# First modulations turned on TensorE, and the sample's latents computed ahead of the past keys

**Profiler page.** One profiled execution on the slowest core, in us unless ns is written; L12 is line 12 of the kernel. 1 busy time (PEld: TensorE's weight loads), 2 busy tenths in 40 slices (PEclk: granted clock), 3 DMA queues, 4 the chain that ended last, 5 costly groups with the idle time before them and its releaser, 6 DMA issues.

```text
span 3906.2 us, 31780 instructions
## 1 busy us (share of the span) xinstructions
PE 2607.1 (67%) x9649; PEld 953.5 (24%) x9649; DVE 2332.3 (60%) x5876; ACT 525.9 (13%) x1288; POOL 2249.5 (58%) x2374
## 2 busy tenths in 40 slices
PE   6778683665555465756456676765656787777799
PEld 2344450231222111212122232222213221111122
DVE  2237688895776457655764566786567567744410
ACT  2234320111110101120111011011101100000000
POOL 1111336657666656665665556456665677777766
PEclk8889875887777785678667878877868899999999
DMA  8945988999999999999999999999999999999999
GB/s 339 322 155 165 316 258 316 386 335 405 402 402 404 415 416 393 398 411 410 405 406 354 403 394 404 401 397 399 414 414 412 393 415 415 415 415 415 415 402 373
DMA packets 482008, 1475.82 MB, mean 378 GB/s; under 512 B 59008, under 2 KB 135344, under 8 KB 481168
## 3 DMA queue, kind: packets, MB, share of 16 engines
q0 software_dynamic: 347792, 1268.25, 82.5%
q1 hardware_dynamic: 108464, 193.49, 13.4%
q10 hardware_dynamic: 25584, 12.06, 1.1%
HBM read 1448.97 MB, written 26.21 MB: 378 GB/s over the span
## 4 chain that ended last, share of the span: by engine, by line
DMA 40%; PE 18%; POOL 17%; DVE 14%; issue 9%; ACT 2%; SPq 1%; ACTq 0%; DVEq 0%; POOLq 0%
DMA A<-in_uv,A 38%; PE P L1008 9%; POOL A L2068 8%; POOL A L2088 8%; DVE A L1889 7%; PE P L916 1%; PE P L726 1%; PE P L950 1%; PE P L663 1%; PE P L745 1%; DVE A L1775 1%; DVE A L1778 1%; PE P L878 1%; SPq L399 1%; DVE A L1777 1%
## 5 line engine op out<-in xcount | busy, mean ns | idle before, releaser
L1008 PE MATMUL P<-A 128*32 128x512 f32 x4608 | 1318.9, 812 | 990.5 <-DMA A<-in_uv,A 965.9
L1889 DVE CUSTOM_DVE_ANT_0 A<-P,A 128x1024 f32<-128x1024 f32 x1052 | 1281.7, 1224 | 1005.3 <-DMA A<-in_uv,A 997.0
L2068 POOL DMA_INDIRECT A<-in_uv,A x1152 | 1112.0, 965 | 727.1 <-DVE A L1889 476.1
L2088 POOL DMA_INDIRECT A<-in_uv,A x1152 | 1091.9, 948 | 570.1 <-issue 300.9
L1008 PEld LDWEIGHTS P<-A 128*32 128x32 f32 x4608 | 269.0, 133 | 1841.2 <-issue 1423.3
L1027 PE MATMUL P<-A 128*128 128x512 f32 (+1 forms) x480 | 235.5, 632 | 28.5 <-DMA A<-in_w_kv 18.6
L878 PE MATMUL P<-A 128*128 128x128 f32 (+2 forms) x832 | 153.9, 320 | 66.0 <-DVE A L1738 65.2
L916 PE MATMUL P<-A 128*128 128x512 f32 (+1 forms) x320 | 163.6, 650 | 15.1 <-DMA A<-in_w_oB 8.0
L865 PE MATMUL P<-A 96*64 96x320 f32 (+9 forms) x320 | 149.9, 566 | 24.1 <-DMA A<-kBp_scratch 11.7
L892 PE MATMUL P<-A 128*64 128x128 f32 (+2 forms) x832 | 137.0, 301 | 36.7 <-ACT A L1371 36.6
L878 PEld LDWEIGHTS P<-A 128*128 128x128 f32 (+2 forms) x832 | 121.6, 213 | 132.5 <-DVE A L1738 85.0
(11 more groups left out here) (190 smaller groups left out, 2166.9 us busy)
## 6 DMA issues: line engine op xcount, KB each, us to landing
A<-in_ada_w POOLq DMA_DIRECT2D x28, 2048.0 KB, 9.9
A<-in_w_kv SPq DMA_DIRECT2D x80, 512.0 KB, 8.5
A<-in_uv,A POOLq DMA_INDIRECT x2304, 10.1
A<-in_w_oA SPq DMA_DIRECT2D x40, 512.0 KB, 6.9
A<-in_w_q SPq DMA_DIRECT2D x40, 512.0 KB, 8.0
A<-in_w_oB SPq DMA_DIRECT2D x40, 512.0 KB, 9.3
A<-in_p_w_q SPq DMA_DIRECT2D x2, 4096.0 KB, 17.0
A<-in_p_w_q SPq DMA_DIRECT2D x8, 512.0 KB, 4.7
```

Of the source, the lines that this page charges most:

```text
L1008: ins = pe.matmul(Y[32 * j:32 * j + 32, b, :], spread[:, w:w + STRIDE], row[:, 512 * b:512 * b + 512], start=(m == 0), stop=(m == STRIDE - ...
L1889: dve.tensor_tensor_reduce(u_slot[b], row, u_slot[b], 1.0, 0.0, ALU.mult, ALU.add, dots[u % 2][:, j:j + 1]).then_inc(sem("dots_done"), 1)
L2068: pool.indirect_dma_start(u_slot[b], None, table, bass.IndirectOffsetOnAxis(ap=expert[u % 2][:, j:j + 1], axis=0)).then_inc(sem(u_gathered ...
L2088: pool.indirect_dma_start(row, None, table, bass.IndirectOffsetOnAxis(ap=expertT[u % 3][:, n:n + 1], axis=0)).then_inc(sem(name), 16)
```

**Starting point.**

- time, median of 3 runs: 3911.13 us (3910.61 to 3913.79)
- profiled execution: 3907.96 us, span 3906.2 us
- busy: PE, DVE, POOL, ACT: 67%, 60%, 58%, 13% of the span
- DMA, mean over the span: 378 GB/s
- largest item of the chain that ended last: DMA A<-in_uv,A, 38%
- PE busy in 0 to 20, 20 to 40, 40 to 60, 60 to 80, 80 to 100, 100 to 120 us: 4.92, 13.56, 13.47, 15.38, 20.00, 11.67 us
- GB/s in the same stretches: 289, 415, 401, 261, 337, 275

**Task.**

```python
mod = silu(c) @ ada_w[layer] + ada_b[layer]            # 2 vectors c; ada_w is 1024 x 6144 in each layer
sh_m, sc_m, g_m, sh_f, sc_f, g_f = split(mod, 6)
h = rmsnorm(x, norm_mix_w) * (1 + sc_m) + sh_m
proj = h @ w_in                                        # 1024 x 672
c_q, c_kv, k_r = rmsnorm(proj[:, :384]), rmsnorm(proj[:, 384:640]), proj[:, 640:]
ckv_all, kr_all = concat([past_ckv, c_kv]), concat([past_kr, k_r])
q = c_q @ w_uq                                         # 16 heads of 96
k_nope, v = split(ckv_all @ w_ukv)                     # 16 heads of 64 + 64
q, k = rope(rmsnorm(q)), rope(rmsnorm([k_nope, kr_all]))
x = x + g_m * (softmax(q k^T * scale + mask) v) @ w_o
# then the expert mixer: top 16 of 16384 experts for each of 8 heads, gathered rows of u and v
...
```

**Change tried.** Group 0's modulations stay on the chip: sixteen small matmuls with columns of the identity turn them into PSUM, and VectorE copies them to their place. A fourth slot (in the space of the prompt's x) lets the first four pieces be requested at once. The sample's latents (new step S) and the turn (new step M) come ahead of A; the loads on SyncE's queue are put in another order, and those of prompt x, iota and masks come last. The same renaming and reordering of steps as on TensorE is made on ScalarE and VectorE.

```diff
 LATE = EARLY + 2
-RAMP = ["ll" + "AAAlAAlAAA" + "BBBBlBBlBB" + "lClClClClCl", "aal" * 8 + "aaaaa", "ssssLssLL",
+RAMP = ["lllSlMS" + "AAASAAAAA" + "BBlBBBlBBBl" + "ClClClClCl", "aal" * 8 + "aaaaa", "ssssLssLL",
         "ccpccpl" * 4 + "e" + "ccpccpl" * 3 + "cpcpl" + "cp" * 5 + "e" + "cp" * 3,
...
         ada_w = [A[:, at:at + 4096].rearrange("p (q n) -> p q n", q=4) for at in (25920, 39712, 35616, 22560, 26656)]
+        ada_w.append(X[:, 0:4096].rearrange("p (q n) -> p q n", q=4))
         csT = cs[:, :].rearrange("p (c s) -> p c s", c=C)
...
-        uses = parts("keys", 0, 2) + parts("values", 0, 2) + parts("keysT", 0, 4) + parts("keys", 1, 2)
-        uses += [("xn", 0, 0), ("values", 1, 0), ("xn", 0, 1), ("values", 1, 1)] + parts("lat", 0, 2)
-        uses += parts("latT", 0, 2) + parts("keysT", 1, 4) + parts("q", 0, 4) + parts("keys", 2, 2) + parts("values", 2, 2)
-        uses += parts("qT", 0, 4) + parts("keysT", 2, 4)
+        uses = parts("xn", 0, 2) + parts("lat", 0, 2) + parts("keys", 0, 2) + parts("values", 0, 2) + parts("latT", 0, 2)
+        uses += parts("keysT", 0, 4) + parts("keys", 1, 2) + parts("values", 1, 2) + parts("keysT", 1, 4)
+        uses += parts("q", 0, 4) + parts("keys", 2, 2) + parts("values", 2, 2) + parts("qT", 0, 4) + parts("keysT", 2, 4)
         sample_uses = len(uses)
...
+        slots_of_pieces = [0, 1, 2, 5, 0, 1, 2, 0, 1] + [1 + q % 2 for q in range(9, 4 * LATE)] + [3 + q % 2 for q in range(4 * LATE, 4 * ADA_GROUPS)]
+        def piece_before(p):
+            return max((q for q in range(p) if slots_of_pieces[q] == slots_of_pieces[p]), default=-1)
         def piece_slot(p):
-            slots = [q % 3 if q < 9 else 1 + (q + 1) % 2 if q < 4 * LATE else 3 + q % 2 for q in range(p + 1)]
+            slots = slots_of_pieces[:p + 1]
             return ada_w[slots[p]], f"ada_w{slots[p]}_loaded", 16 * slots.count(slots[p])
...
-            def pass_mods(lo, hi, name):
-                sp.wait_ge(sem("mods_summed"), hi)
-                for q in range(4):
-                    load(mod_rows(lo, hi, q), mods_of(lo, hi)[32 * q:32 * q + 2, :].rearrange("s (g n) -> s g n", n=ADA_BLOCK), f"{name}_stored")
-                sp.wait_ge(sem(f"{name}_stored"), 16 * 4)
-                for s in range(2):
-                    load(modTv[:, s, 2 * lo:2 * hi, :], mod_dram[s, 2 * lo:2 * hi, :].rearrange("j (p c) -> p j c", c=C), f"{name}_loaded")
             load(cT[:, 0:2 * C].rearrange("p (s c) -> p s c", s=2), a["c"].rearrange("s (p c) -> p s c", c=C), "c_loaded")
             sp.wait_ge(sem("cleared"), 4)
             biases_of_mods(0, 1, "biases_loaded")
-            load(ident[:, :], a["ident"], "const_loaded")
+            load(ident[:, :], a["ident"], "ident_loaded")
             load(xt[PT][0:DEC, :], a["xs"], "xs_loaded")
+            load(normv, a["norms"].rearrange("n (p c) -> p n c", c=C), "const_loaded")
+            load(qkw[:, :], a["qkw"].partition_broadcast(128), "const_loaded")
+            load(head_gain[0:NOPE, :], a["qkw"].rearrange("(x e) -> e x", x=2)[0:NOPE, :], "const_loaded", allow_slow_non_contiguous=True)
+            load(rope[:, :], a["rope"], "const_loaded")
+            load(rows_r[:, :], a["lora"].partition_broadcast(128), "const_loaded")
+            load(w_in, a["w_in"].rearrange("(p c) n -> p c n", c=C), "w_in_loaded")
             load(pastT, a["past_ckvT"].rearrange("(c p) n -> p c n", c=2), "past_lat_loaded")
             load(past_kr, a["past_kr"].rearrange("(b p) n -> p b n", b=2), "past_lat_loaded")
             load(w_ukv, a["w_ukv"].rearrange("(c p) n -> p c n", c=2), "w_ukv_loaded")
-            load(rope[:, :], a["rope"], "const_loaded")
-            load(qkw[:, :], a["qkw"].partition_broadcast(128), "const_loaded")
-            load(head_gain[0:NOPE, :], a["qkw"].rearrange("(x e) -> e x", x=2)[0:NOPE, :], "const_loaded", allow_slow_non_contiguous=True)
-            load(normv, a["norms"].rearrange("n (p c) -> p n c", c=C), "const_loaded")
-            load(iota[:, :], a["iota"], "const_loaded")
-            load(masks[:, :], a["masks"], "const_loaded")
-            load(rows_r[:, :], a["lora"].partition_broadcast(128), "const_loaded")
-            load(w_in, a["w_in"].rearrange("(p c) n -> p c n", c=C), "w_in_loaded")
             load(w_uq, a["w_uq"].rearrange("(c p) n -> p c n", c=3), "w_uq_loaded")
-            pass_mods(0, 1, "mods0")
+            sp.wait_ge(sem("ada_used"), 4)
+            sp.wait_ge(sem("mods_summed"), 1)
             biases_of_mods(1, EARLY, "biases_loaded")
             biases_of_mods(EARLY, LATE, "biases_loaded")
             for t in range(PT):
                 load(xt[t], a["xp"][rows_of(t), :], "x_loaded")
+            load(iota[:, :], a["iota"], "x_loaded")
+            load(masks[:, :], a["masks"], "x_loaded")
...
                     g, h = p // 4, p % 4
-                    if h == 0 and g >= 2:
+                    if h == 0 and g == 1:
+                        pe.wait_ge(sem("mix_gains_ready"), 1)
+                    elif h == 0 and g >= 2:
                         pe.wait_ge(sem("mods_summed"), g - 1)
...
                 if i == 0:
-                    pe.wait_ge(sem("const_loaded"), 16 * 8)
+                    pe.wait_ge(sem("ident_loaded"), 16)
                 pe.wait_ge(sem("xn_ready"), norm_at["mix0", t] + 1)
...
                 yield
-                if n == 0:
-                    pe.wait_ge(sem("const_loaded"), 16 * 8)
                 turn_keys(n)
...
-            def latents_of_first_tile():
-                turn_rows(1, 0)
-                turn_rows(1, 1)
-                yield
-                multiply_latents(1, 0)
-                multiply_latents(1, 1)
-                yield
-                turn_latents(1, 0)
-                turn_latents(1, 1)
+            def latents_of_tile(i):
+                turn_rows(i, 0)
+                turn_rows(i, 1)
+                yield
+                multiply_latents(i, 0)
+                multiply_latents(i, 1)
+                yield
+                turn_latents(i, 0)
+                turn_latents(i, 1)
+                yield
+            def turn_first_mods():
+                pe.wait_ge(sem("mods_summed"), 1)
+                for c in range(C):
+                    for q in range(2):
+                        rows = ident[:, :].rearrange("p (j n) -> p j n", j=2)[:, :, 32 * q:32 * q + 2]
+                        ins = pe.matmul(P[64 * q:64 * q + 64, 7, 4 * c:4 * c + 4], first_mods[:, c:ADA_BLOCK:C], rows,
+                                        start=True, stop=True, skip_group_check=True)
+                ins.then_inc(sem("mods_turned"), 1)
                 yield
...
                 if i:
-                    act.wait_ge(sem("x_loaded"), 16 * PT)
+                    act.wait_ge(sem("x_loaded"), 16 * (PT + 2))
...
                 now, ahead = n - 2, n - 1
-                new = 0 <= ahead < TILES
+                new = 1 <= ahead < TILES
                 if new:
...
-            def gains(kinds, name, turns=1):
-                dve.wait_ge(sem(name), 16 * 2 * turns)
+            def gains(kinds, name=None, turns=1):
+                if name:
+                    dve.wait_ge(sem(name), 16 * 2 * turns)
                 for kind in kinds:
...
-            dve.wait_ge(sem("const_loaded"), 16 * 8)
-            step(dve.memset(head_gain[NOPE:QK, :], 1.0))
-            dve.tensor_scalar(head_gain[0:NOPE, 0:1], head_gain[0:NOPE, 0:1], float(QK) ** -0.5, None, ALU.mult).then_inc(sem("head_gain_ready"), 1)
-            step(dve.tensor_scalar(qkw[:, 0:QK], qkw[:, 0:QK], float(QK) ** -0.5, None, ALU.mult))
+            def place_first_mods():
+                dve.wait_ge(sem("mods_turned"), 1)
+                step(dve.tensor_copy(modTv[:, :, 0:2, :], P[:, 7, 0:4 * C].rearrange("p (c j s) -> p s j c", j=2, s=2)))
+                dve.wait_ge(sem("const_loaded"), 16 * 5)
+                gains(("mix0",)).then_inc(sem("mix_gains_ready"), 1)
+                step(dve.memset(head_gain[NOPE:QK, :], 1.0))
+                dve.tensor_scalar(head_gain[0:NOPE, 0:1], head_gain[0:NOPE, 0:1], float(QK) ** -0.5, None, ALU.mult).then_inc(sem("head_gain_ready"), 1)
+                step(dve.tensor_scalar(qkw[:, 0:QK], qkw[:, 0:QK], float(QK) ** -0.5, None, ALU.mult))
+                yield
             def project(n):
                 now, ahead = n - 2, n - 1
-                new = 0 <= ahead < TILES
+                new = 1 <= ahead < TILES
                 if new:
                     divide("mix0", ORDER[ahead])
                 if now >= 2:
                     norm_queries(now - 1)
                 yield
-                if new:
-                    if ahead == 0:
-                        gains(("mix0",), "mods0_loaded").then_inc(sem("mix_gains_ready"), 1)
                 sum_key_squares(n)
...
-            def latents_of_first_tile():
-                divide("mix0", ORDER[1])
-                yield
-                norm_latents(1)
+            def latents_of_tile(i):
```

(27 more changed lines are left out.)

**After the run.** New time over old: 1.0015, so close to no change.

The changed kernel took 3913.85 us (median of 33 runs, 3906.2 to 3920.91), against 3908.3 us for the kernel before in runs beside it (34 runs). The ratio is 1.0015 with a 95% interval of 1.001 to 1.0021, so the kernel became slower by some 5.9 us (3.9 to 8.2, the interval times 3908.3). Single executions of one kernel spread over 14 us, so the two profiled spans (3906.2 and 3907.6 us) say little about the whole, and the stretch in which the change acts is read on the timeline.

What follows compares the result with a forecast made beforehand. In the first 120 us a chain of short steps between TensorE, ScalarE and VectorE was taken as the bound, no engine being full. Most of 22 us saved goes on moved work: 3911 - 6 = 3905 us, range 3892 to 3915.

Steps and rivals of the forecast that it cites:

- the sum of what stands behind the latents: Before the first attention: latents end at 54 us, two key blocks bring 81, and the queries' store starts at about 100.
- The trip through DRAM goes away, and the gains come 22 us sooner: Ahead of the sample's latents: dropping the 18.7 us DRAM path has the gains ready near 40 us, some 22 us sooner.
- Four pieces in flight bring the sum forward: In the opening conditioning: with four pieces in flight, the modulations' sum itself comes at about 34 us.
- Two key blocks of 12.5 us each, and 2 us of multiply, behind the latents: Behind the latents: two past-key blocks in series, sharing one buffer, 54 + 2 + 2 x 12.5 = 81 us.
- Step C gets shorter by a piece and by earlier landings, so the queries' store starts near 100 us: Before the first attention: one 1.92 us piece fewer and earlier landings; store at about 100 us instead of 105.
- The end of this stretch counts in full later: After the first 120 us: conditioning pieces on GpSimd's queue await the first keys, so all later stages follow; 6 us gained.
- The strongest way to the other side: Start: pieces and input weights land near 45 us, wait unfilled; first attention about 8 us later, 3919 us; slower chance 0.16.

**Why the prediction was wrong.**

The forecast was 6 us faster, and 5.9 us slower came. That 3913.85 us still lies within 3892 to 3915 is luck: the range reached past the time of the kernel before, and that kernel measured 3908.3 us in the runs beside it. The forecast started from 3911.13, and 5.9 us above that is outside the range.

The main cause of the measured outcome is that no block of past keys is worked on any more while the weights land: both blocks stand behind the sample's latents in program order, and took 32.9 us there. Before, the first block ran while the conditioning and input weights were still landing, and the second was multiplied while the modulations went through DRAM and normed while the latents were multiplied. With the turn on TensorE and everything else as before, the first attention came at 116.52 us. With the new order of steps and the fourth slot on top, and the key weights still loaded early, it came at 130.89; the kernel before had 123.93 and the changed one 132.50. The new order of loads with the old order of steps leaves the wait as empty, as the first block then stands still until its weights are there at 44.12 us, and gave 133.60. So in the changed kernel the order of steps, with the neutral fourth slot, accounts for 14.4 of the 16.0 us behind 116.52, but putting it back alone would not have helped.

The step of the prediction that failed is the sum of what stands behind the latents: two blocks at 27 us took 32.9, and from there to the store of the queries, at 19 us, it took 24.1. With latents that ended 3.4 us late, the store came 14.4 us later than forecast. Step by step:

- *The trip through DRAM goes away, and the gains come 22 us sooner.* Right in mechanism. From the sum (40.52 to 41.21 us) to the end of the gains (43.63 + 0.24 = 43.87) it took 2.7 us, where I put 5 for the turn, the copy and the gains. But the sum began at 40.52 us, where I put 34, as the fourth piece was not used before 37.15 us. The gains were complete at 43.87 us instead of the forecast 40. Start to start they came 18.1 us sooner than before (43.63 against 61.75), and not 22.
- *Four pieces in flight bring the sum forward.* Wrong. With three slots instead of four the fourth piece was requested 11.6 us later and used 0.16 us later; from 24 to 38 us DMA moved 407 to 422 GB/s in all eight kernels.
- *Two key blocks of 12.5 us each, and 2 us of multiply, behind the latents.* The right step, mis-sized, and the largest error. It took 90.33 - 57.43 = 32.9 us, 16.4 us a block, where I put 27. Behind its multiply of the keys a block took 13.1 and 12.9 us, so the 12 to 13 were nearly right. But that multiply, 3.5 and 3.4 us, stands in each block, 7.0 us in all, where I had 2 once: I had taken the next block's multiply as hidden, but TensorE's order has the turn of a block ahead of the next multiply. Part of the 13 us is a slow turn: 3.55 and 3.24 us, where the turns before took 2.51 and 1.95. TensorE waits for VectorE ahead of each (5.64 and 2.51 us), and its granted clock was 0.50 from 70 to 72 us, as the first turn began (0.79 over 58 to 74 us). With latents that ended 3.4 us later than forecast (57.43 instead of 54), this makes the 9.3 us by which the blocks' end missed 81 us.
- *Step C gets shorter by a piece and by earlier landings, so the queries' store starts near 100 us.* Wrong. The conditioning piece that left step C by its letter stands just ahead of the query matmuls all the same, at 90.33 us. From the conditioning piece ahead of the query matmuls to the store it took 114.43 - 90.33 = 24.1 us, against 105.31 - 81.53 = 23.8 before; I had put 19. That is the other 5.1 us of the miss: the store came at 114.43 us, 9.1 us later than before and not 5 sooner (the forecast counted the 5.3 us from 105.31 to 100 as 6).
- *The end of this stretch counts in full later.* Largely right. In seven kernels the shift of the first attention and that of the whole time go together: -7.4 us and -3.1 (-7.0 to 0.4) with the turn on TensorE and nothing else, 8.6 and 5.9 (3.9 to 8.2) in the changed kernel, and in variants of it 7.0 and 5.9 (2.0 to 9.8) with the key weights loaded early, 9.0 and 9.4 (4.7 to 13.7) with three slots, 9.7 and 12.5 (7.8 to 17.6) with the old steps and three slots, 11.4 and 13.3 (8.6 to 18.4) with one key block first, 30.5 and 32.4 (26.6 to 38.3) with the trip through DRAM back. The 8.6 us of the profiled execution lie just above the changed kernel's interval, so a small part may be made good later; no run tests it.
- *The strongest way to the other side* was the one that came about, in its mechanism and nearly in size: nothing fills the wait, both blocks come behind it, attention 8 us late. It named 45 us for the landings; a fourth piece at 37.15 us was enough, because the path behind it was longer than I counted.

On clock and loads, the profile and the Trainium skill can be read together. From 24 to 38 us the changed kernel had 5.56 us of matmuls in 14, with a wait of 8.40 us ahead of the fourth piece, and the granted clock was 0.50; that is the lower of the two levels, 1.2 GHz. From 48 to 58 us it was busy all through, and had 0.90. In the kernel before, 30 to 42 us held 9.18 us of matmuls at 0.97. In windows of the kernel after (start and end, length, busy time and instructions of PE, PEld, DVE, ACT, POOL, then granted clock, DMA share, GB/s; PEld is TensorE's load of weights):

```profile
24.00:38.00 14.00, 5.56 (x28) 1.74 (x32) 0.00 (x0) 0.00 (x0) 2.21 (x3) 0.50 1.03 420
...
48.00:58.00 10.00, 10.00 (x33) 4.50 (x32) 0.00 (x0) 0.90 (x3) 0.00 (x0) 0.90 1.02 412
58.00:74.00 16.00, 10.36 (x37) 6.22 (x36) 7.37 (x17) 7.13 (x17) 0.00 (x0) 0.79 0.74 287
```

The Trainium skill, "TensorE: Matmul & The Clock Gate", section "Part 1: The HAM clock gate", says that the low level is the default and that activity releases it; by that rule a wait left empty is also paid in the matmuls that follow. The traces agree in direction: the fourth conditioning piece took 3.23 us right after the wait, and a like piece 1.92 us in the kernel before at 81.53 us, where TensorE had been busy. Likewise the 32 matmuls of the latents took 11.01 us behind a wait in the changed kernel, and 9.25 in the kernel before with nothing but the turn put on TensorE, where the engine had been busy ahead of them; but they took 11.08 in the kernel before too, so there the change loses nothing by it. The granted clock by itself is not enough to show it: in the changed kernel with three slots it reads 1.00 from 24 to 38 us, and the fourth piece still took 3.64 us behind a wait of 8.37.

The key weights landed at 26.1 us when requested at 6.9 us, and at 43.8 us when requested behind the input weights, at 14.9. From the views of transfers up to 45 us, before and after (size, median us from request to landing):

```profile
A<-in_w_ukv SPq DMA_DIRECT2D x1, 2048.0 KB, 19.2
A<-in_w_ukv SPq DMA_DIRECT2D x1, 2048.0 KB, 28.9
```

The Trainium skill, "DMA: Bandwidth & Descriptors", section "Queues, rings and completion order", says that each DMA engine takes turns between the queues that have work. The trace agrees as far as it goes: in the first 45 us of the changed kernel GpSimd's queue took 53.8% of the engines' time and SyncE's 37.9%, side by side, while within SyncE's queue the key weights came after the input weights ahead of them (34.3 us).

**What to carry to other kernels.**

Before moving work off a wait, ask what the wait was filled with. A shorter trip is worth only what ran in its shadow allows: here removing 18.7 us of trip moved the first attention by 7.4 us, and putting the shadow's work (two blocks of 16.4 us) behind the critical step cost 14.4 us of it with the key weights loaded early, and 16.0 with the new order of loads. Count a block in program order, with its multiply and its turn in series, by the distance between like rows in the trace, and cost a piece by where it stands relative to the mark, not by the letter that it carries. Where DMA is at its full rate, a fourth slot did not bring the fourth piece sooner; what moved a landing was the place of a load in its queue, and that decides which step can start. Work that is to fill a wait needs both: a place ahead in program order and weights that have landed.

**What the runs showed of the hardware that I had not expected.**

Small transfers through DRAM were slow while the queues were full. Four stores of 4 KB each, issued at 41.61 us with the trip put back into the changed kernel, let the loads behind them be issued only at 54.28 us, and those let VectorE go on at 63.34 us, with DMA at 417 GB/s from 48 to 58 us: 22.5 us from the sum to the gains, for a turn that costs TensorE 2.09 us.

How long one transfer took depended on what was ahead of it: the key weights (2048 KB) took 19.2 us to land when requested early and 28.9 us when requested behind 2688 KB of input weights.

A request of the fourth conditioning piece 11.6 us earlier changed the use of its data by 0.16 us.
